# Routing tokens between the second gates of layer 1 instead of behind them, and issuing the experts' down gathers one per step

## The chip, the cores and the metric

The kernel runs on all 8 cores of one Trainium2 chip, four cores on each of its two dies. Every core computes one batch row of 2048 tokens by itself; no data goes from core to core. The metric is the device time of the slowest core in microseconds (us), the median over runs.

## What is computed

Two decoder layers of width 1024 on `x` (8, 2048, 1024), and a last RMSNorm. Cut to what matters here:

```python
for l in range(2):
    xn = rmsnorm(x, attn_norm[l])
    # mixer: gated short conv branch + latent attention; then the two gates and w_o:
    merged = sigmoid(g_conv) * y_conv + sigmoid(g_mla) * y_mla
    x = x + merged @ w_o[l]
    hn = rmsnorm(x, ffn_norm[l])
    if l == 0:  x = x + swiglu(hn, w_gate, w_up, w_down)          # width 2816
    else:                                                         # mixture of experts
        logits = hn @ router                                      # 8 experts
        top_w  = softmax(top 2 of the logits)
        x = x + sum over the 2 experts of top_w * swiglu(hn, wg[e], wu[e], wd[e])   # width 1408
return rmsnorm(x, final_norm)
```

## The kernel before

**Layout.** The residual `XRES` lies transposed in SBUF, features on the partitions (8 chunks of 128) and 2048 tokens along the free axis, in fp32. Tokens go in four tiles t of 512. Almost all other SBUF data shares one arena of 145,440 bytes a partition whose views are laid over each other by stage. Each engine (TensorE as `pe`, ScalarE as `act`, VectorE as `dve`, GpSimd as `pool`, SyncE as `sp`) runs one straight list of instructions, and named semaphores hold them together; `pe_acc` (L627) issues every accumulating group of matmuls, so most matmuls carry its line.

**Stages.** For each layer: the mixer with attention, the convolution, the gates. Layer 0 then has its dense feed-forward stage, layer 1 a barrier, the routing, the experts, and the output.

**The gates** (`pe_gates`, `act_gates`, `dve_gates`, ordered by `gate_steps`). For tile t there are eight channel steps j. In one step TensorE does four groups: WGA and WGB (8 matmuls each), WCO and WMO (4 each), all of 512 columns. ScalarE takes two sigmoids, VectorE two multiplications and an addition into `MERGED`. Then come eight groups `wo` (8 matmuls each) of the output projection, and VectorE adds each to `XRES` (L1225, signal `mix_res`). In layer 0 the statistics and the normalization of the tile before are woven into these steps; in layer 1 nothing is.

**Routing** (`pe_route`, `act_route`, `dve_moe`). All three compute engines first drain and wait for each other (`barrier`); only then does SyncE load the constants CF (with a fp32 identity) and the router. For each tile: eight squares on ScalarE (L571), eight all-ones matmuls (L603), 32 small fp32 matmuls for the logits that hold the residual and stream the 8 columns of GR (router times gain), four matmuls that turn the rstd to token partitions (L840), eight normalizations on VectorE (L1091), the router's top 2 (`dve_route`, 15 dependent small ops), the positions in each expert's list (`pe_rank`, `dve_rank`), 32 bf16 transposes of the normalized tile (L855) copied to `HT` (L1009), and 32 fp32 transposes of the residual (L816) copied by ScalarE to `YS` (L999) and written to DRAM as `XD` by SyncE (L1823). GpSimd scatters the rows of `HT` to the expert lists `XG` with two indirect DMAs per 128 tokens (L1617). After the last tile, `dve_table` (71 dependent small ops, L1314 to L1326) lays the blocks out. When 66 of them are done, GpSimd gathers the first block's tokens (L1629).

**Experts** (`pe_moe`, `pool_moe`). There are 15 blocks, big ones of 512 tokens and small ones of 256 in turn. For each: gather and transpose the tokens, `up` in 11 steps f (gate and up, 16 matmuls, then silu L1033 and a multiplication L1513), `down`. GpSimd fetches the weights by indirect DMAs (L1624): gate/up in 3 pieces, each released by the step that frees its place, and down in 6 pieces, issued in one run when the down phase of the block two before is done. The weight buffers alternate between two slots; a piece whose expert is already in the slot has its indices out of bounds and is skipped. The down buffers lie over `XRES`.

**Output.** The experts' rows are gathered from DRAM (`YD`, L1685), weighted (L1540), normalized (L1041 to L1046, L1529) and written.

Of the kernel before, what the change touches and what calls it, by code (L numbers as in the profile page):

```python
# [40 lines left out]
    128, 136, 144, 152, 160, 168, 232, 236, 237, 301, 316, 331)  # L41
# [43 lines left out]
def stat_groups():  # L85

    out = []
    for l in LAYERS:
# [6 lines left out]
        if l == 0:  # L95
            out += [((l, "F", t), 8, D) for t in T4]
        else:
            out += [((l, "R", t), 8, D) for t in T4]
# [78 lines left out]
def gate_steps(l, t):  # L177

    g = ("F", t - 1) if l == 0 and t > 0 else None
    steps = []  # L180
    for j in range(KC):
        steps.append(("gate", j))
# [11 lines left out]
    return steps + [("wo", j) for j in range(KC)]  # L194
# [25 lines left out]
def build_nc():  # L220
# [8 lines left out]
    cf_d = din("cf", [128, C_END])  # L229
    cb_d = din("cb", [128, 384])  # L230
# [22 lines left out]
    with contextlib.ExitStack() as es:  # L253
# [58 lines left out]
        XN = [al.get([KC, TT], BF16)]  # L312
        SQ = [al.get([TT], BF16) for _ in range(2)]
        RS = al.get([TT], F32)
        cf_off = al.off
# [41 lines left out]
        al = Alloc()  # L357
        CF = al.get([C_END], F32)
        IDENTF = CF[:, 0:128]
        ROUT = al.get([KC, NE], F32)  # L360
        GR = al.get([KC, NE], F32)
        LG = al.get([6, 4 * NE], F32)
        SM = al.get([4, 4], F32)
        DM = al.get([16], F32)
        MASK = al.get([16 * NE], BF16)
        BASE = al.get([17, NE], F32)
        SLF = al.get([2, 16], F32)
        SLI = al.get([2, 16], I32)
        T64 = [al.get([8, 8], F32) for _ in range(3)]
        POS = al.get([8, 8], F32)  # L370
        PO = al.get([2, NE], F32)
        TV = al.get([27, NE], F32)
        ROWS = al.get([2, 16], F32)
# [3 lines left out]
        YIDX = al.get([2, 16], I32)  # L377
        EU = al.get([3, 32], F32)
        EUI = al.get([32], I32)
        COMB = al.get([4, 16], F32)  # L380
        SS = al.get([3, 16], F32)
        F1_SQ = [al.get([TT], BF16) for _ in range(2)]
        F1_RS = al.get([TT], F32)
# [4 lines left out]
        XS = [al.get([D], BF16) for _ in range(4)]  # L388
        gu_off = al.off
        GUR = [al.get([NF * 2 * D], BF16) for _ in range(2)]  # L390
        assert al.off <= ARENA_BYTES, al.off
# [4 lines left out]
        al = Alloc(gu_off + 14 * 4096)  # L396
        HNT = [al.get([KC, TT], BF16) for _ in range(2)]
        HT = [al.get([D], BF16) for _ in range(8)]
        assert al.off <= ARENA_BYTES, al.off
# [9 lines left out]
        SQ_OF = {"R": F1_SQ}  # L409
        RS_OF = {"kv": RS, "q": RS, "R": F1_RS}  # L410
# [129 lines left out]
        def barrier(eng, works=True):  # L540

            if works:
                eng.drain().then_inc(stage_end.sem, 1)
# [284 lines left out]
        def pe_route(pe):  # L828
            pe.wait_ge(rout_g.sem, rout_g[0])
            for t in T4:  # L830
# [12 lines left out]
                if t > 0:  # L843
                    pe_rank(pe, t - 1)
# [1095 lines left out]
```

## Time and profile before

| | us |
|---|---|
| median of 3 runs (lowest, highest) | 2881.22 (2878.95, 3156.16) |
| the profiled execution | 2863.29 |
| its span on core 1, the slowest | 2861.7 |
| spans of cores 0 to 3 | 2826.6 to 2861.7 |
| spans of cores 4 to 7 | 2787.5 to 2795.6 |
| TensorE busy in the span (core 1) | 2430.5 (85%) |
| VectorE, ScalarE, GpSimd busy | 1079.7, 868.8, 369.4 |
| mean granted TensorE clock, core 1 | 0.922 of full |

A time of the table is from one profiled execution, except for the first line. A span runs from a core's first to its last instruction. The busy share of an engine says how long it worked, not whether anything waited for it; that stands in the chain of waits. The granted clock has two levels here, 1.00 (2.4 GHz) and 0.50 (1.2 GHz).

### The profile page before, as it was taken

What the parts mean: (1) busy time and instruction counts of PE and PEld (TensorE: products, weight loads), DVE (VectorE), ACT (ScalarE), POOL (GpSimd) and SP (SyncE); (2) the same over time, 40 slices, a digit from 0 to 9 for tenths busy, and PEclk for the clock granted to TensorE, in tenths of its full rate; (3) what the DMA queues carried; (4) which work ended last, traced back from release to release, by engine and by line L of the source; (5) the groups of instructions that cost most, each with busy time, mean ns of one, the idle gap of its engine ahead of it and who ended that gap; (6) DMA issues with size and microseconds to landing.
All of it is one profiled execution on the core that took longest, in us unless ns stands there. A gap on an engine that the chain in (4) does not pass through costs nothing.

```text
span 2861.7 us, 36358 instructions; the slowest of 8 cores (2787.5 to 2861.7 us)
## 1 busy us (share of the span) xinstructions
PE 2430.5 (85%) x11908; PEld 1193.6 (42%) x11908; DVE 1079.7 (38%) x1725; ACT 868.8 (30%) x1605; POOL 369.4 (13%) x431
## 2 busy tenths in 40 slices
PE   4778899999999999778889999863899999999940
PEld 1333344444444444233334444652455545545520
DVE  5754054444234134665426333224112221222236
ACT  2577921233110101367861111332121111112112
POOL 1000001011010110000000000014223222222022
PEclk8899999999999999889999999656999999999975
DMA  8886997996442330245995200124855345435158
GB/s 194 122 117 86 119 159 120 120 106 86 64 49 34 41 38 12 63 106 126 217 196 120 42 15 1 50 100 174 223 144 176 100 137 151 153 94 151 38 195 311
DMA packets 156866, 325.56 MB, mean 114 GB/s; under 512 B 65936, under 2 KB 76560, under 8 KB 150544
## 3 DMA queue, kind: packets, MB, share of 16 engines
q0 software_dynamic: 112128, 198.60, 38.6%
q1 hardware_dynamic: 44560, 124.64, 15.0%
q8 instruction: 105, 1.72, 0.2%
q14 instruction: 73, 0.60, 0.1%
HBM read 424.72 MB, written 138.67 MB: 197 GB/s over the span
## 4 chain that ended last, share of the span: by engine, by line
PE 75%; DMA 9%; issue 5%; DVE 5%; ACT 4%; another core or an unknown queue 2%; ACTq 0%; SPq 0%; POOL 0%; DVEq 0%; POOLq 0%
PE PS L627 66%; DMA XG<-ARENA 4%; PE PS L704 3%; PE PS L688 3%; DMA out<-ARENA 2%; ACT ARENA L939 1%; PE PS L603 1%; PE PS L816 1%; DVE ARENA L1164 1%; ACT ARENA L1023 1%; DMA YD<-ARENA 1%; DMA XRES<-xT 1%; ACT ARENA L571 1%; DVE ARENA L1091 1%
## 5 line engine op out<-in xcount | busy, mean ns | idle before, releaser
L627 PE MATMUL PS<-ARENA 128*128 128x512 bf16 (+2 forms) x8272 | 1741.3, 370 | 113.0 <-DVE ARENA L1513 35.9
L627 PEld LDWEIGHTS PS<-ARENA 128*128 128x128 bf16 (+1 forms) x8272 | 812.1, 99 | 992.5 <-issue 195.2
L939 ACT ACTIVATE ARENA<-PS 128x512 bf16<-128x512 f32 (+3 forms) x640 | 303.1, 531 | 73.5 <-PE PS L691 32.0
L704 PE MATMUL PS<-ARENA 128*128 128x512 bf16 (+3 forms) x640 | 235.4, 369 | 85.1 <-ACT ARENA L939 83.6
L1033 ACT ACTIVATE ARENA<-PS 128x512 f32<-128x512 f32 (+1 forms) x165 | 82.0, 498 | 592.0 <-PE PS L627 547.0
L1513 DVE TENSOR_TENSOR ARENA<-ARENA,PS 128x512 bf16<-128x512 f32 (+1 forms) x165 | 92.9, 564 | 407.2 <-PE PS L627 292.2
L688 PE MATMUL PS<-ARENA 96*128 96x512 bf16 (+3 forms) x640 | 232.1, 371 | 4.7 <-DVE ARENA L1132 4.1
L627 PE MATMUL PS<-XRES,ARENA 128*128 128x512 bf16 x1012 | 222.6, 381 | 13.5 <-DVE ARENA L1523 7.1
L975 ACT ACTIVATE ARENA<-PS 128x512 f32<-128x512 f32 x128 | 75.9, 597 | 308.1 <-PE PS L627 299.2
L990 ACT ACTIVATE ARENA<-PS 128x512 f32<-128x512 f32 x88 | 52.5, 597 | 363.4 <-PE PS L627 363.4
L1217 DVE TENSOR_TENSOR ARENA<-ARENA,PS 128x512 f32<-128x512 f32 x128 | 87.7, 688 | 189.1 <-PE PS L627 176.9
L704 PEld LDWEIGHTS PS<-ARENA 128*128 128x128 bf16 x640 | 64.5, 101 | 218.0 <-issue 195.0
L627 PEld LDWEIGHTS PS<-XRES,ARENA 128*128 128x128 bf16 x1012 | 99.1, 98 | 132.3 <-issue 18.2
L1474 DVE TENSOR_TENSOR ARENA<-ARENA,PS 128x512 bf16<-128x512 f32 x88 | 60.6, 688 | 242.4 <-PE PS L627 237.9
L1523 DVE COPY ARENA<-PS 128x512 f32<-128x512 f32 x92 | 63.6, 692 | 210.6 <-PE PS L627 187.9
L1091 DVE SCALAR_TENSOR_TENSOR ARENA<-XRES,VECS,ARENA 128x512 bf16<-128x512 f32 x128 | 87.5, 746 | 81.4 <-ACT ARENA L595 81.2
L571 ACT ACTIVATE ARENA<-XRES 128x512 bf16<-128x512 f32 x128 | 75.9, 624 | 138.2 <-PE PS L603 106.5
L1171 DVE TENSOR_TENSOR ARENA<-PS,ARENA 64x512 bf16<-64x512 f32 x64 | 44.1, 689 | 194.3 <-ACT ARENA L949 192.9
L1483 DVE TENSOR_TENSOR XRES<-XRES,PS 128x512 f32<-128x512 f32 x128 | 88.0, 687 | 63.0 <-PE PS L627 63.0
L1624 POOL DMA_INDIRECT XRES<-wd_e,ARENA x90 | 89.5, 994 | 172.2 <-PE PS L627 151.4
L1583 POOL DMA_DIRECT2D WGUB<-wgu_e x88 | 45.7, 520 | 492.8 <-DMA WGUB<-wgu_e 429.9
L603 PE MATMUL PS<-ARENA,ONESB 128*128 128x512 bf16 x168 | 70.3, 443 | 34.4 <-ACT ARENA L571 29.7
(129 smaller groups left out, 1502.8 us busy)
## 6 DMA issues: line engine op xcount, KB each, us to landing
WGUB<-wgu_e POOLq DMA_DIRECT2D x88, 512.0 KB, 9.5
XG<-ARENA SPq DMA_DIRECT2D x33, 1024.0 KB, 10.6
YD<-ARENA SPq DMA_DIRECT2D x46, 512.0 KB
ARENA<-XND SPq DMA_DIRECT2D x16, 1024.0 KB, 10.1
XRES<-xT SPq DMA_DIRECT2D x4, 2048.0 KB, 13.0
XND<-ARENA SPq DMA_DIRECT2D x8, 1024.0 KB, 10.3
ARENA<-w_in POOLq DMA_DIRECT2D x4, 2048.0 KB, 31.3
XD<-ARENA SPq DMA_DIRECT2D x16, 512.0 KB
```

The lines of the kernel that those rows point to most:

```text
L571: act.activation(out=SQ_OF.get(st, SQ)[no % 2], in_=stat_src(g, i), func=AF.Square).then_inc(squared.sem, 1)
L603: pe.matmul(PS[7][:], lhsT=ONESB[:], rhs=SQ_OF.get(g[1], SQ)[SQ_NO[g, i] % 2], start=i == 0, stop=i == n - 1, skip_group_check=True).then_ ...
L627: last = pe.matmul(out, lhsT=lhsT, rhs=rhs, start=i == 0, stop=i == n - 1, skip_group_check=True)
L688: mm = pe.matmul(bank[:, c0:TT], lhsT=KT[0:96, h, kc * 128:(kc + 1) * 128], rhs=QT[0:96, (8 * t + h) % Q_SLOTS, c0:TT], start=True, stop=k ...
L704: pe.matmul(PS[3 + h % 2][:, c0:TT], lhsT=V[:, kc, h // 2, 64 * (h % 2):64 * (h % 2) + 128], rhs=PT[n % 4][:, c0:TT], start=kc == 0, stop= ...
L939: act.activation(out=PT[n % 4][:, c0:TT], in_=PS[n % 3][:, c0:TT], func=AF.Exp, scale=SCALE).then_inc(prob.sem, 1)
L1033: act.activation(out=M_SG[no % 2][:, 0:w], in_=PS[2 * (no % 2)][:, 0:w], func=AF.Silu).then_inc(m_silu.sem, 1)
L1091: dve.scalar_tensor_tensor(out=out, in0=XRES[:, k, tsl(t)], scalar=vcol(col), in1=RS_OF.get(st, RS_A), op0=ALU.mult, op1=ALU.mult).then_in ...
L1217: dve.tensor_tensor(out=G_SG[i], in0=G_SG[i], in1=PS[bank][:], op=ALU.mult).then_inc(gate_mul.sem, 1)
L1483: dve.tensor_tensor(out=XRES[:, j, tsl(t)], in0=XRES[:, j, tsl(t)], in1=PS[4 + no % 2][:], op=ALU.add).then_inc(ffn_res.sem, 1)
L1513: dve.tensor_tensor(out=HMID[:, f, 0:w], in0=M_SG[no % 2][:, 0:w], in1=PS[2 * (no % 2) + 1][:, 0:w], op=ALU.mult).then_inc(m_hid.sem, 1)
L1624: return pool.indirect_dma_start(out=dst, out_offset=None, in_=src[:, :], in_offset=bass.IndirectOffsetOnAxis(ap=col, axis=0), bounds_chec ...
```

## The change

Routing of tile t - 1 goes into the gates of tile t of layer 1 (t = 1 to 3); only tile 3 is routed behind the gates. The barrier, the squares, the all-ones statistics, the normalization of the transposed tile and its bf16 transposes are gone. Instead:

- **Logits** (`pe_logit`, `pe_turn`): 8 fp32 matmuls hold GR (8 columns) and stream the residual's 512 tokens; ScalarE copies the 8 rows, four small matmuls turn them, VectorE copies them (`dve_logit`).
- **Residual** (`pe_quarter`, `act_quarter`): the fp32 transposes are issued two at a time ("quarters" of 128 tokens by 256 features) between the groups of the gates, into PS[7], and ScalarE copies each to a token tile `XR`, of which there is one for tiles 0 to 12. SyncE writes it to XD.
- **Statistics and normalization** (`act_stat`, `dve_token`): ScalarE squares the token tile with an accumulated sum, then Ln and Exp on one column; VectorE multiplies the token tile by the rstd and the gain row `GAINB` straight into `HT`.
- `dve_route`, `pe_rank` and `dve_rank` stand between the `wo` groups. GpSimd's scatters wait for `token`.
- SyncE loads the constants during the gates (`routing_constants`), the identity and the gain as inputs of their own; the arena's small views move.
- **Down gathers**: each of the six waits until step q of the block named `beside` is done.

```diff
+        if l == 1 and t > 0 and j == 0:
+            steps.append(("logit", t - 1))
+        if l == 1 and t > 0 and j in (2, 4, 6):
+            steps.append(("token", 4 * (t - 1) + j // 2 - 1))
...
+        if l == 1 and t > 0:
+            if j % 2 == 1:
+                steps.append(("stat", 4 * (t - 1) + j // 2))
+    for j in range(KC):
+        steps.append(("wo", j))
+        if l == 1 and t > 0 and j in (0, 1, 4):
+            steps.append({0: ("token", 4 * t - 1), 1: ("route", t - 1), 4: ("rank", t - 1)}[j])
+    return steps
 
...
+        XS = [view(o, [D], BF16) for o in (1024, 5120, 9216, 13312)]
...
+        XR = [view(o, [D], F32) for o in (86016, 53248, 57344, 61440)]
+        HT = [view(o, [D], BF16) for o in (w1_off + 16384, w1_off + 22528, sq_off, sq_off + 2048)]
...
+                        if l == 1 and t > 0:
+                            if j == 0:
+                                pe_logit(pe, t - 1)
+                            else:
+                                pe_quarter(pe, 16 * (t - 1) + 2 * j)
...
+                        if l == 1 and t > 0 and j == 0:
+                            pe_turn(pe, t - 1)
...
+        def pe_quarter(pe, n):
+
+            i, x = quarters[n]
+            if x == 0:
+                pe.wait_ge(mix_res.sem, mix_res[1, i // 4, KC - 1])
+            if n < 48 and n % 16 == 0:
+                pe.wait_ge(logit.sem, logit[n // 16])
+            elif n < 48:
+                pe.wait_ge(xt_sb.sem, xt_sb[quarters[n - 1]])
+            elif n < 54:
+                pe.wait_ge(merged.sem, merged[1, NT - 1, KC - 1])
+            elif n % 2 == 0:
+                pe.wait_ge(xt_sb.sem, xt_sb[quarters[n - 5]])
+            ps = quarter_ps(n)
+            for k in range(2):
+                mm = pe.transpose(ps[:, k * 128:(k + 1) * 128], XRES[:, 2 * x + k, i * 128:(i + 1) * 128], IDENTF)
+            mm.then_inc(xt_ps.sem, 1)
+
+        def pe_logit(pe, t):
+
+            if t == 0:
+                pe.wait_ge(rout_in.sem, rout_in[3])
+                pe.wait_ge(rout_g.sem, rout_g[0])
+                pe.wait_ge(logged.sem, logged[GROUPS[-1]])
+            else:
+                pe.wait_ge(rank.sem, rank[t - 1, 4])
+            pe.wait_ge(mix_res.sem, mix_res[1, t, KC - 1])
+            pe_acc(pe, PS[7][0:NE, :], [(GR[:, k, :], XRES[:, k, tsl(t)]) for k in range(KC)]).then_inc(logit_t.sem, 1)
+
+        def pe_turn(pe, t):
+
+            pe.wait_ge(logit_sb.sem, logit_sb[t])
+            for b in range(4):
+                mm = pe.matmul(PS[7][:, b * NE:(b + 1) * NE], lhsT=LT8[0:NE, b * 128:(b + 1) * 128], rhs=IDENTF[0:NE, 0:NE],
+                               start=True, stop=True, skip_group_check=True)
+            mm.then_inc(logit_ps.sem, 1)
 
         def pe_rank(pe, t):
             if t > 0:
                 pe.wait_ge(rank.sem, rank[t - 1, 4])
...
         def pe_route(pe):
...
+            pe_logit(pe, NT - 1)
+            for n in range(16):
+                pe_quarter(pe, 16 * 3 + n)
+                if n == 3:
+                    pe_turn(pe, NT - 1)
             pe_rank(pe, NT - 1)
+            pe.wait_ge(xt_sb.sem, xt_sb[15, 3])
...
+        def act_logit(act, t):
+            act.wait_ge(logit_t.sem, logit_t[t])
+            act.copy(out=LT8[0:NE, :], in_=PS[7][0:NE, :]).then_inc(logit_sb.sem, 1)
+
+        def act_quarter(act, n):
+            i, x = quarters[n]
+            if x == 0 and 0 < i <= 12:
+                act.wait_ge(xd_out.sem, xd_out[i - 1])
+                act.wait_ge(token.sem, token[i - 1])
+            if n == 48 + 4:
+                act.wait_ge(gate_ps.sem, gate_ps[1, NT - 1, KC - 1, 3])
+            act.wait_ge(xt_ps.sem, xt_ps[i, x if n < 48 else x // 2 * 2 + 1])
+            act.copy(out=xr_of(i)[:, 256 * x:256 * x + 256], in_=quarter_ps(n)).then_inc(xt_sb.sem, 1)
+
+        def act_stat(act, i):
+
+            t, b = i // 4, i % 4
+            if t > 0 and b == 0:
+                act.wait_ge(scat[(t - 1) % 2].sem, scat[(t - 1) % 2][t - 1, 7])
+            act.wait_ge(xt_sb.sem, xt_sb[i, 3])
+            act.activation(out=HT[b], in_=xr_of(i), func=AF.Square, accum_out=TS[:, 0, i:i + 1]).then_inc(tok_sum.sem, 1)
+            act.wait_ge(tok_sum.sem, tok_sum[i])
+            act.activation(out=TS[:, 1, i:i + 1], in_=TS[:, 0, i:i + 1], func=AF.Ln, bias=EPS, scale=1.0 / D
+                           ).then_inc(tok_log.sem, 1)
+            act.wait_ge(tok_log.sem, tok_log[i])
+            act.activation(out=TS[:, 2, i:i + 1], in_=TS[:, 1, i:i + 1], func=AF.Exp, scale=-0.5).then_inc(tok_rs.sem, 1)
+
...
+            act_logit(act, NT - 1)
+            for b in range(4):
+                for x in range(4):
+                    act_quarter(act, 16 * 3 + 4 * b + x)
+                act_stat(act, 12 + b)
+            act.wait_ge(route.sem, route[NT - 1, 12])
...
+        def dve_logit(dve, t):
+            dve.wait_ge(logit_ps.sem, logit_ps[t])
+            dve.tensor_copy(out=LRAW, in_=PS[7][:, 0:4 * NE]).then_inc(logit.sem, 1)
+
+        def dve_token(dve, i):
+
+            dve.wait_ge(tok_rs.sem, tok_rs[i])
+            dve.scalar_tensor_tensor(out=HT[i % 4], in0=xr_of(i), scalar=TS[:, 2, i:i + 1], in1=GAINB, op0=ALU.mult, op1=ALU.mult
+                                     ).then_inc(token.sem, 1)
...
+                if (l, t) == (1, 0):
+                    dve.wait_ge(gate_ps.sem, gate_ps[1, 0, KC - 1, 3])
+                    dve.memset(BASE[:, 0, :], 0.0).then_inc(base_0.sem, 1)
+                    dve.wait_ge(rout_in.sem, rout_in[3])
+                    dve.tensor_tensor(out=GR, in0=ROUT, in1=VECS[:, 24:32].unsqueeze(2).to_broadcast([128, KC, NE]),
+                                      op=ALU.mult).then_inc(rout_g.sem, 1)
...
+            dve_logit(dve, NT - 1)
+            dve_route(dve, NT - 1)
+            for b in range(2):
+                dve_token(dve, 12 + b)
             dve_rank(dve, NT - 1)
+            for b in range(2, 4):
...
-            def down(b, before):
+            def down(b, before, beside):
+
                 z = SLOT[b]
                 if before is not None:
                     pool.wait_ge(y_ps.sem, y_ps[before, BLOCKS[before][2] - 1, 1])
                 for q, fs in enumerate(DN_PART):
+                    if beside is not None:
+                        pool.wait_ge(m_ps.sem, m_ps[beside, q, 1])
                     weights(DR[z][:, fs[0] * D:(fs[-1] + 1) * D], wd_e[q], WIDX[:, b:b + 1]).then_inc(dr_in[z][q].sem, 16)
...
+            pool.wait_ge(xd_out.sem, xd_out[15])
             gate_up(0, None)
-            pool.wait_ge(xt_ps.sem, xt_ps[15, 1])
-            down(0, None)
-            pool.wait_ge(ht_ps.sem, ht_ps[NT - 1, 3])
...
-                    down(after, before)
+                    down(after, before, big)
...
-                    down(small, big)
+                    down(small, big, small)
...
-            barrier(pe)
...
+            def routing_constants():
+                sp.wait_ge(conv_v.sem, conv_v[1, NT - 1, 3, 4])
+                sp.dma_start(out=GAINB, in_=gffn.to_broadcast([128, D])).then_inc(rout_in.sem, 16)
+                sp.wait_ge(gate_ps.sem, gate_ps[1, 0, KC - 1, 3])
+                sp.dma_start(out=ROUT, in_=router[0].rearrange("(c p) e -> p c e", p=128)).then_inc(rout_in.sem, 16)
+                sp.dma_start(out=IDENTF, in_=ident_d[:]).then_inc(rout_in.sem, 16)
+                sp.dma_start(out=CF, in_=cf_d[:]).then_inc(rout_in.sem, 16)
+
+            def residual(i):
+
+                sp.wait_ge(xt_sb.sem, xt_sb[i, 3])
+                sp.dma_start(out=XD[i * 128:(i + 1) * 128, :], in_=xr_of(i)).then_inc(xd_out.sem, 16)
 
```

## Rows read from the trace of the kernel before

**Rows 1.** Spans and mean granted TensorE clock of cores.

```profile
core 1: 2861.7 us, clock 0.922
...
core 5: 2795.6 us, clock 0.931
```

**Rows 2.** Core 1 by stretches: us, busy PE, PEld, DVE, ACT, POOL, clock, DMA, GB/s.

```profile
1609.60:1781.00 171.40, 166.24 (x768) 74.91 (x768) 66.06 (x96) 28.67 (x48) 0.00 (x0) 1.00 0.02 8
...
1795.90:1978.30 182.40, 114.77 (x584) 96.27 (x584) 55.04 (x207) 58.13 (x90) 30.89 (x32) 0.58 0.25 94
```

**Rows 3.** The same view of one tile of layer 0 gates.

```profile
551.34:610.31 58.97, 57.23 (x265) 25.73 (x266) 27.26 (x41) 17.73 (x28) 5.67 (x11) 1.00 0.94 120
```

**Rows 4.** Timeline of core 1: start, us, engine, line, tiles, count, idle before.

```profile
1781.05 13.97 PE L627 MATMUL PS<-ARENA 128*128 128x512 bf16 x64 [1.74 <-DVE ARENA L1221]
...
1795.13 0.69 DVE L1225 TENSOR_TENSOR XRES<-XRES,PS 128x512 f32<-128x512 f32 x1 [1.04 <-PE PS L627]
...
1953.45 0.96 DVE L1279 TENSOR_TENSOR ARENA<-ARENA,PS 128x8 f32<-128x8 f32 x4 [10.61 <-PE PS L825]
...
1956.55 0.22 DVE L1314 TENSOR_TENSOR ARENA<-ARENA 128x64 f32<-128x64 f32 x1
...
1978.33 0.99 POOL L1629 DMA_INDIRECT ARENA<-XG,ARENA  x1 [11.46 <-DVE ARENA L1314]
```

**Rows 5.** Timeline of core 5: last projection, first token gather.

```profile
1781.26 13.97 PE L627 MATMUL PS<-ARENA 128*128 128x512 bf16 x64 [1.74 <-DVE ARENA L1221]
...
1951.70 0.99 POOL L1629 DMA_INDIRECT ARENA<-XG,ARENA  x1 [11.03 <-DVE ARENA L1314]
```

**Rows 6.** Timeline of core 1, the output stage: statistic and row multiplications.

```profile
2775.76 1.06 ACT L1041 ACTIVATE ARENA<-ARENA 128x1024 bf16<-128x1024 f32 x1 [43.22 <-DVE ARENA L1540]
...
2776.95 2.67 DVE L1540 SCALAR_TENSOR_TENSOR ARENA<-ARENA 128x1024 f32<-128x1024 f32 x2 [1.29 <-DMA ARENA<-YD,ARENA]
...
2778.57 0.20 ACT L1046 ACTIVATE ARENA<-ARENA 128x1 f32<-128x1 f32 x1
```

**Rows 7.** Timeline of core 1 in the routing: fp32 matmuls and transposes.

```profile
1804.81 13.66 PE L627 MATMUL PS<-ARENA,XRES 128*128 128x8 f32 x64
...
1818.40 1.86 PE L840 MATMUL PS<-ARENA 1*128 1x1 f32 x8
...
1820.19 3.88 PE L816 MATMUL PS<-ARENA,XRES 128*128 128x128 f32 x16
...
1827.53 1.05 PE L816 MATMUL PS<-ARENA,XRES 128*128 128x128 f32 x8
```

**Rows 8.** Timeline of core 1, a small block of the experts.

```profile
2263.42 7.15 PE L627 MATMUL PS<-ARENA 128*128 128x256 bf16 x64
...
2264.61 0.38 ACT L1033 ACTIVATE ARENA<-PS 128x256 f32<-128x256 f32 x1 [19.73 <-PE PS L627]
...
2265.63 1.00 POOL L1624 DMA_INDIRECT XRES<-wd_e,ARENA  x1 [0.27 <-issue]
...
2273.92 13.81 PE L627 MATMUL PS<-ARENA 128*128 128x256 bf16 x112 [3.35 <-DVE ARENA L1513]
```

**Rows 9.** Groups of instructions, layer 0 gates: table loads.

```profile
L593 ACT ACT_TABLE_LOAD x3 | 3.8, 1283 | 4.8 <-PE PS L603 4.8
```

**Rows 10.** Stretches of the routing on core 1, columns as rows 2.

```profile
1804.80:1818.40 13.60, 13.60 (x65) 13.56 (x64) 5.39 (x8) 2.51 (x3) 0.00 (x0) 0.50 0.01 1
1827.50:1830.60 3.10, 2.19 (x20) 1.68 (x17) 0.00 (x0) 2.73 (x5) 0.00 (x0) 1.00 0.00 0
```

**Rows 11.** DMA issues: queue, count, KB each, median us to landing.

```profile
ARENA<-XD SPq DMA_DIRECT2D x16, 512.0 KB, 8.3
out<-ARENA SPq DMA_DIRECT2D x16, 512.0 KB, 5.8
```

**Rows 12.** Who waited for whom, core 1, routing: total, times, longest.

```profile
ACT ARENA L1009 <- remote: 15.3, 4, 4.9
```

**Rows 13.** Timeline of core 6, up phase of a small block.

```profile
2034.17 19.38 PE L627 MATMUL PS<-ARENA 128*128 128x256 bf16 x176
```

More of the change, by code:

```diff
@@ L761, in pe_gates @@
                         pe_acc(pe, PS[6][:], [(WMO[:, k, js], ATT[:, k, tsl(t)]) for k in range(4)]).then_inc(gate_ps.sem, 1)
+                        if l == 1 and t > 0 and j == 0:
+                            pe_quarter(pe, 16 * (t - 1) + 1)
+                    elif step[0] == "rank":
+                        pe_rank(pe, step[1])
                     elif step[0] == "wo":
@@ L975, in act_gates @@
                             act.activation(out=G_SG[i], in_=PS[3 * (j % 2) + i][:], func=AF.Sigmoid).then_inc(gate_sig.sem, 1)
+                            if l == 1 and t > 0 and j > 0:
+                                act_quarter(act, 16 * (t - 1) + 2 * j + i)
+                        if l == 1 and t > 0 and j == 0:
+                            for n in range(2):
+                                act_quarter(act, 16 * (t - 1) + n)
+                    elif step[0] == "logit":
+                        act_logit(act, step[1])
+                    elif step[0] == "stat":
+                        act_stat(act, step[1])
         def act_ffn(act):
@@ L1086, in dve_norm @@
                     dve.wait_ge(gate_ps.sem, gate_ps[l, t, KC - 1, 3])
-            else:
-                out, col, done = HNT[t % 2][:, k, :], 16 + l * 8 + k, hn
-                if t >= 2 and k == 0:
-                    dve.wait_ge(ht_ps.sem, ht_ps[t - 2, 3])
             dve.scalar_tensor_tensor(out=out, in0=XRES[:, k, tsl(t)], scalar=vcol(col), in1=RS_OF.get(st, RS_A), op0=ALU.mult,
@@ L1226, in dve_gates @@
                                           ).then_inc(mix_res.sem, 1)
+                    elif step[0] == "logit":
+                        dve_logit(dve, step[1])
+                    elif step[0] == "token":
+                        dve_token(dve, step[1])
+                    elif step[0] == "route":
+                        dve_route(dve, step[1])
+                    elif step[0] == "rank":
+                        dve_rank(dve, step[1])
+                if (l, t) == (1, 0):
[11 more added lines that the diff above has]
+                                     ).then_inc(token.sem, 1)
         def dve_route(dve, t):
-            pb = PS[4 + t % 2]
             def v3(i):
```

225 lines of the change are left out of this document (84 added, 141 removed).

## The prediction

> **What bounds the kernel now.** First the table of cores: core 1 is the slowest, and core 5, on the other die, ends 66 us sooner [rows 1]; the time is that of the slowest, so core 1's rows carry the sum. Then the table by stretches [rows 2]: the gates of layer 1's first three tiles take 171.4 us, a pitch of 57.15 us a tile, with TensorE busy 97% at the full clock; in the 182.4 us of routing behind them it is busy 63%, at a mean clock of 0.58. The same gates of layer 0 have a pitch of 58.97 us (551.34 to 610.31, edges read off the chain of waits, [rows 3]): eight statistics matmuls of 512 columns (1.7 us) are woven in there, and the table loads that ScalarE does for them cost TensorE nothing. The timeline ends this: the last output projection starts at 1781.05 and the first token gather at 1978.33 [rows 4], so **routing holds 197.3 us of core 1's path**; on core 5 it is 1781.26 to 1951.70, 170.4 us [rows 5].
>
> The profiled execution took 2863.3 us, 17.9 us under the median of 2881.2; I sum against 2863.3 and add the 17.9 at the end.
>
> **Part 1, what is left behind the gates.** Tiles 0 to 2 go into the gates of tiles 1 to 3; only tile 3 follows. I count from the start of the last output projection.
> - Projection: 14 us of matmuls, but VectorE now also does in it the token op, of a shape that takes 1.33 us (two in 2.67, [rows 6]), 13 routing ops and 11 rank ops. Rank takes 3.1 us (1953.45 to 1956.55, [rows 4]), so 0.28 us an op, and route 3.7 us. Eight additions of 0.69 us with 0.1 us between [rows 4], plus 1.5 + 3.7 + 3.1, and a start at 1.9 us: the residual is ready at 16.7 us instead of 14.8.
> - Logits: 8 matmuls fp32 with 8 columns held and 512 streamed. No row shows that shape. fp32 matmuls leave two records each (64 for 32, [rows 7]), so 16 records. Below: the bf16 pace of 512 columns, 64 in 13.97 us [rows 4], 0.22 each, gives 3.5 us. Above: a transpose of 128 columns, eight in 1.05 us [rows 7], 0.13 us, four times that and 16 times: 8.4 us. I take 6, the middle. The Trainium skill (FP8 and Floating Point Precision, TensorE Precision Notes) says true fp32 takes four passes through the array: by that the logits would be 6.9 us.
> - From 22.7 us ScalarE leads: a copy of the logits (0.9 with latency), then for four tiles four copies of 256 columns (0.38 each, [rows 8], 0.47 with waits) and a statistic. The statistic took 3.0 us with a table load (2775.76 to 2778.77, [rows 6]), so 1.7 without the load's 1.28 [rows 9]; I take 1.85. Four times 3.75 is 15: route may start at 39.
> - Route 3.7, two token ops 2.6, rank 3.1, two token ops 2.7, then the table as before, 21.8 us (1956.55 to 1978.33). The sum is 73 us. The 8 scatters start at rank's end and run under the table; so does the write of the last residual tile, for which the first weight gather now waits.
>
> **Core 1: 197.3 to 73, -124 us. Core 5: -97.** The barrier's drain and the constants' load go with it, as do the stats, the 32 normalizations (L1091) and the bf16 transposes.
>
> **Part 2, what the gates take on**, per tile, on TensorE unless covered:
> - logits 6; turning them back: 8 records took 1.86 us [rows 7] at the low clock; I take 1.0 at the full one.
> - 32 fp32 transposes. Sixteen took 3.88 us in a stretch at clock 0.50, 0.24 each, and eight took 1.05 us a little later at the full one, 0.13 each [rows 7, 10]. The gates run at the full clock, so 4.2 us; 7.8 if not.
> - rank's two matmuls and the wait for route: 0.6; the logits' wait for the last addition (ready 2.2 us after TensorE, less 1.7 us of gate matmuls in between): 0.6.
> - Tile boundaries. Channel step j is now 5.7 us long. After the fourth quarter's copy (5.5 us into an odd step) ScalarE does a statistic with a table load (8.6), VectorE the token op (10.0), ScalarE reloads the sigmoid table (1.28, [rows 9]), the sigmoid and the next copy end at 11.1. TensorE needs that copy at 10.3: a stall of 0.8 us, three times a tile, 2.4. The copy also waits until the residual tile's write has landed; the like write of 512 KB took 5.8 us in the median [rows 11], landing at 11.4 in place of 10.6 at worst, so nearly hidden. If it takes the 8.3 us of the reads, the stall is 4.0 us: that is my upper end, +29 us over nine boundaries; the lower end is no stall, -7.
>
> Sum 14.8 us a tile, **+44 for three**. POOL takes 24 of its 32 scatters here; its weight copies were done long before. SP's residual writes share its queue with two XND loads, each ahead of its need by a tile. Behind ScalarE's wait for a write stands the second sigmoid, and behind that VectorE's multiply: the 0.8 us contains them.
>
> **Part 3, late signals.** On core 1 ScalarE waits four times 3.8 us for "remote" during the scatter bursts, at most 4.9 [rows 12]; on cores 4 to 7 the same view has no such row. In the gates the burst falls on the logits' handshakes, TensorE to ScalarE and back, where TensorE has no other work. I charge three bursts at 4 us, **+12** (0 to +21, when both sides of a handshake are late).
>
> **Part 4, one down gather per step.** On core 1 a small block's up phase is 7.15 us, a gap of 3.35 and 13.8 more [rows 8]; on core 6 the same 176 matmuls run through in 19.38 us [rows 13]. The gap comes while POOL issues six down gathers and one more back to back, 1.27 us apart (1.00 and 0.27 idle, [rows 8]); both weight gathers that stand alone and bursts of four token gathers leave no gap. Those signals that arrive late are TensorE's own. The change puts a step between two: 1.76 us in a small block (19.38 over 11), twice that in a big one. If that cures it: 24.3 - 19.4 = 4.9 us, seven times, **-34**; otherwise 0. Behind the waits in POOL's queue is the next gate/up gather: released by the second step until now, it goes out behind the sixth, 10.5 us into a small block; its weights are read only after the rest of that block and its down phase. The small block's own down weights are all asked for by 10.5 us and read at about 21. Both are covered; if not, TensorE would wait there at most for the transfers' own time. I take the -34: the gathers that already go out one per released step are the nearest case, and they show no gap.
>
> **Sum:** -124 + 44 + 12 - 34 = -102, 2863.3 to 2761; with the 17.9, **2779 us** (-3.5%). Core 5 would come to 2795.6 - 97 + 44 = 2743, so core 1 stays the slowest.
>
> **Rivals.**
> - *The spacing cures nothing* (it doesn't do what it says): late signals come with any run of gathers, and 1.75 us is not far from 1.27. Against: the lone gathers. Then -68: **2813**.
> - *The weave is dear and the spacing idle*: writes at 8.3 us (+29), logits at the upper end (+2.4 four times), bursts +9. 2813 + 29 + 10 + 9 = **2861**; with the spacing working, 2827. For: one buffer for twelve tiles. Against: the DMA share of this stretch is 0.02 [rows 2].
> - *Slower: the clock falls in the gates.* In the routing stage 13.6 us of fp32 matmuls, TensorE busy 100%, ran at 0.50 [rows 10]: at 1.2 GHz, and the clock did not rise until something else came. If logits, turns and transposes bring the gates down, each us of their 171.5 us of bf16 work spent at the low clock costs another. From 102 us on (59% of it) nothing is gained; if all of it, 2779 + 171 = **2950**. The Trainium skill (TensorE: Matmul & The Clock Gate, Part 4) says a transpose doesn't count as TensorE being busy; by that rule the gates' clock could fall. Against: transposes are a tenth of the woven time and bf16 surrounds each pair; layer 0's interleaving kept its pace; only the logits' 6 us stand alone.
> - *Better*: no late signals in the gates and no boundary stalls: 2779 - 12 - 7 = 2760, with short logits 2750.
>
> **How the numbers follow.** Forecast 0.42, spacing idle 0.25, dear weave 0.15, clock 0.10, better 0.08. Two per cent, about what can be told from no change, is 57.6 us: 2824 to 2939. Faster by more: the forecast (0.40), most of idle spacing (0.17), better 0.08, together 0.65. Slower by more: the clock, and its lesser forms only in part, 0.10. The rest, 0.25, within. Range **2750 to 2861**: from the better case to the dear weave, leaving out the clock's 0.10 and as much again for the tails.
>
> **What would show it.** From the last projection's start to the first token gather: 73 us. The woven tiles' pitch: 72 us (57.15 + 14.8), 76 with late signals on core 1, at clock 1.00; 0.5 there would show the clock rival. Sixteen logit records in 6 us. Small blocks of 19.4 us without a gap on cores 0 to 3, or 24 with it. ScalarE waiting at quarter copies for XD writes would show the dear weave. What makes the whole wrong is a TensorE wait in the gates that I have in no list.

## The result and the profile after

| | before | after |
|---|---|---|
| median of four runs each, us | 2880.1 | 2741.8 |
| runs | 2869.5 to 2881.2 | 2739.9 to 2742.2 |
| profiled execution | 2863.3 | 2742.2 |
| slowest core of it | core 1, 2861.7 | core 3, 2740.5 |

The ratio is 0.9533, interval 0.9486 to 0.958: **4.7% faster**, 138 us. Forecast were 2779 (-3.5%) and 2750 to 2861; the time fell 8 us below that range. Of each four executions one ran with a die at a clearly lower clock: the two medians include it, the runs listed here and below, the ratio and its interval leave such executions out.

Spans of cores, columns as [rows 1]:

```profile
core 1: 2734.0 us, clock 0.946
...
core 3: 2740.5 us, clock 0.948
...
die 0 (median of its cores): 2732.6 us, clock 0.948
die 1 (median of its cores): 2729.9 us, clock 0.946
```

Before, core 1 was 66 us behind core 5 [rows 1]; now the dies end 3 us apart. Next core 1 by stretches, columns as [rows 2]: the gates of one woven tile, what is left of the routing, the experts.

```profile
1682.10:1753.00 70.90, 67.69 (x316) 30.93 (x315) 31.07 (x63) 31.42 (x57) 7.82 (x8) 1.00 0.16 61
1836.60:1891.10 54.50, 13.84 (x58) 6.80 (x58) 24.36 (x100) 11.61 (x34) 14.69 (x16) 0.62 0.30 116
1891.20:2634.80 743.60, 692.40 (x4020) 382.12 (x4020) 164.85 (x269) 128.78 (x226) 180.17 (x181) 0.98 0.53 149
```

The woven tile takes 70.9 us at the full clock, 13.8 more than before. TensorE is busy for 67.7 of them. The timeline of core 1's tail answers [rows 4, 7]:

```profile
1837.21 7.03 PE L648 MATMUL PS<-XRES,ARENA 128*8 128x512 f32 x16 [1.29 <-DVE XRES L1293]
...
1845.19 1.05 PE L886 MATMUL PS<-ARENA 8*128 8x8 f32 x8
...
1861.78 0.18 PE L895 MATMUL PS<-ARENA,CB 128*128 128x32 bf16 x1 [8.02 <-DVE ARENA L1352]
...
1891.07 0.99 POOL L1711 DMA_INDIRECT ARENA<-XG,ARENA  x1 [13.47 <-DVE ARENA L1403]
```

From the last additions' start (1823.9) to the first token gather are 67.2 us, from the projection's start 69.2. A small block of the experts, core 1, answers [rows 8]: no gap.

```profile
2164.39 19.38 PE L648 MATMUL PS<-ARENA 128*128 128x256 bf16 x176
```

Core 1's sum: gates 3 x 13.8 = +41.3; tail 197.3 to 69.2, -128; experts (first token gather to the output stage's first gather) 787.3 to 743.7, -43.6; output stage 96.1 to 99.1, +3: together -127.7. The slowest core is now another, 6.5 us behind, hence -121 between the profiled executions; the other 17 us of the 138 are discussed below. Of core 3's 6.5 us, 4.6 lie in its small blocks, four of which took up to 1.4 us too long.

### The profile page after: what moved, and what is told of

The parts are those of the page before. It is cut to its first block, busy times and chain, and to the rows that moved or that the text cites. A ratio compares the mean times of both kernels' runs of the same rounds, so it can differ in the third digit from the quotient of the medians.

```text
span 2740.5 us, 35767 instructions; the slowest of 8 cores (2724.8 to 2740.5 us)
## 1 busy us (share of the span) xinstructions
PE 2344.2 (86%) x11556; PEld 1111.5 (41%) x11556; DVE 1075.3 (39%) x1709; ACT 884.7 (32%) x1671; POOL 372.4 (14%) x431
## 4 chain that ended last, share of the span: by engine, by line
PE 72%; DMA 10%; ACT 5%; DVE 5%; issue 5%; POOL 1%; SPq 0%; ACTq 0%; DVEq 0%; POOLq 0%
PE PS L648 64%; DMA XG<-ARENA 4%; PE PS L725 3%; PE PS L709 3%; DMA out<-ARENA 2%; ACT ARENA L988 2%; DMA ARENA<-XG,ARENA 2%; PE PS L624 1%; DMA YD<-ARENA 1%; DVE ARENA L1232 1%; DMA XRES<-xT 1%; DMA ARENA<-TABD 1%; DVE ARENA L1159 1%; PE PS L922 1%; ACT ARENA L996 1%
## 5 line engine op out<-in xcount | busy, mean ns | idle before, releaser
L648 PEld LDWEIGHTS PS<-ARENA 128*128 128x128 bf16 (+1 forms) x8272 | 803.0, 98 | 950.1 <-issue 173.1
L648 PE MATMUL PS<-XRES,ARENA 128*128 128x512 bf16 (+1 forms) x1076 | 253.3, 396 | 12.3 <-issue 5.9
L1597 DVE TENSOR_TENSOR ARENA<-ARENA,PS 128x512 bf16<-128x512 f32 (+1 forms) x165 | 92.6, 563 | 360.6 <-PE PS L648 325.1
L648 PEld LDWEIGHTS PS<-XRES,ARENA 128*128 128x128 bf16 (+1 forms) x1076 | 105.2, 98 | 153.8 <-issue 41.1
L595 ACT ACTIVATE ARENA<-XRES 128x512 bf16<-128x512 f32 x96 | 57.6, 624 | 116.4 <-PE PS L624 100.2
L709 PEld LDWEIGHTS PS<-ARENA 96*128 96x128 bf16 x640 | 63.6, 99 | 48.8 <-issue 18.2
L922 PE MATMUL PS<-CB,ARENA 128*128 128x128 bf16 x368 | 30.0, 230 | 61.0 <-DMA ARENA<-XG,ARENA 47.5
## 6 DMA issues: line engine op xcount, KB each, us to landing
WGUB<-wgu_e POOLq DMA_DIRECT2D x88, 512.0 KB, 9.4
YD<-ARENA SPq DMA_DIRECT2D x46, 512.0 KB, 3.6
XD<-ARENA SPq DMA_DIRECT2D x16, 512.0 KB, 2.6
```

The lines of the kernel that those rows point to most:

```text
L648: last = pe.matmul(out, lhsT=lhsT, rhs=rhs, start=i == 0, stop=i == n - 1, skip_group_check=True)
L709: mm = pe.matmul(bank[:, c0:TT], lhsT=KT[0:96, h, kc * 128:(kc + 1) * 128], rhs=QT[0:96, (8 * t + h) % Q_SLOTS, c0:TT], start=True, stop=k ...
L1597: dve.tensor_tensor(out=HMID[:, f, 0:w], in0=M_SG[no % 2][:, 0:w], in1=PS[2 * (no % 2) + 1][:, 0:w], op=ALU.mult).then_inc(m_hid.sem, 1)
```

## The experiments

Theory A: rows of gathers issued back to back by GpSimd make TensorE's signals late on one die. Rival B: the late signals went with something else. Two terms below: a *hidden step* is VectorE's multiplication that ends one of the 11 steps of an `up` phase (L1597; L1513 in the kernel before), and *remote* stands in the profile for a wait whose end it puts down to no instruction or queue that it can name.

**1. Down gathers in a burst again.**

```diff
-                    down(after, before, big)
+                    down(after, before, None)
...
-                    down(small, big, small)
+                    down(small, big, None)
```

> The changed kernel with its down gathers issued back to back again, all else kept. Theory A (the bursts of down gathers make TensorE's signals late on cores 0 to 3): the experts stage of core 1, from the first token gather to the first gather of the output stage, goes back from 743.7 to about 787 us, the small blocks show a gap again, and the time is 2742 + 44 = 2786 us, up to 2804 if the 17.9 us between the profiled execution and the median of before come from the same signals. Theory B (the late signals went with something else: the barrier, the old routing stage, the placement of buffers, or the state of that die in the executions measured): the stage stays at 744 us and the time at 2742.

Measured: 2776.7, 2786.1, 2813.1 us. On this chip the affected die is cores 4 to 7; the spans of the profiled run:

```profile
core 1: 2734.5 us, clock 0.945
...
core 5: 2776.7 us, clock 0.942
...
core 7: 2811.4 us, clock 0.937
```

The other die stays at 2724 to 2735. The ratio to before is 0.967, interval 0.952 to 0.982, and overlaps the changed kernel's; the trace has to decide. Core 5's experts stage takes 789.4 us, core 7's 815. A small block on core 5, TensorE and then GpSimd:

```profile
2177.49 5.40 PE L648 MATMUL PS<-ARENA 128*128 128x256 bf16 x48
2184.10 1.91 PE L648 MATMUL PS<-ARENA 128*128 128x256 bf16 x16 [1.20 <-DVE ARENA L1597]
2190.57 13.78 PE L648 MATMUL PS<-ARENA 128*128 128x256 bf16 x112 [4.56 <-DVE ARENA L1597]
```

```profile
2178.43 1.00 POOL L1706 DMA_INDIRECT XRES<-wd_e,ARENA  x1 [15.04 <-PE PS L648]
2179.70 1.01 POOL L1706 DMA_INDIRECT XRES<-wd_e,ARENA  x1 [0.27 <-issue]
...
2184.77 0.99 POOL L1706 DMA_INDIRECT XRES<-wd_e,ARENA  x1 [0.27 <-issue]
2186.03 0.99 POOL L1706 DMA_INDIRECT ARENA<-WGUB,ARENA  x1 [0.27 <-issue]
```

The gap of before is back (1.20 and 4.56 us here). It begins inside a row of seven gathers 1.27 us apart (2178.4 to 2187.0) and ends 3.6 us behind it. Who waited for whom in core 5's experts stage (total, times, longest):

```profile
DVE ARENA L1597 <- remote: 57.5, 8, 16.3
ACT ARENA L1105 <- remote: 47.5, 8, 14.9
```

Core 1 in the same execution has no such row, and core 1 of the changed kernel one of 1.5 us in this stage. Theory A holds; B falls. Two limits: the changed kernel itself was not run on this chip (the other die beside it, and experiment 3, stand in for it), and the edit moves the gathers' transfers together with their issue, so no run here tells which of the two delays a signal.

**2. The kernel before, with the spacing alone.**

```diff
                 for q, fs in enumerate(DN_PART):
+                    if beside is not None:
+                        pool.wait_ge(m_ps.sem, m_ps[beside, q, 1])
```

> The kernel before with one edit: its down gathers one per step. Theory A: core 1's experts stage goes from 787 to 744, the slowest core from 2880 to 2836, to 2818 if the 17.9 us belong to it; routing stays at 197 us on core 1. Theory B: 2880, and the small blocks of cores 0 to 3 keep their gap of 4 to 5 us.

Measured: 2821.5, 2822.7, 2823.3 us; the kernel before on the same chip 2862.8, 2868.2, 2897.3. Core 5 of the affected die needs 742.2 us for the experts, but still 192.6 for routing, counted from the last projection's first addition (core 1, on the other die, 168.5). So the spacing gains by itself: 45 us between the medians, ratio 0.981, though with a wide interval (0.966 to 0.996). **It also took the scatter here**: three runs within 2 us in place of three over 34. The 17.9 us between the profiled execution of before and its median were then most likely of this kind, not a constant.

**3 and 4. Only the small, only the big blocks spaced** (one of the two edits of experiment 1 each).

> The changed kernel with the big blocks' six down gathers back to back, the small blocks' still one per step. By my prediction only the burst in a small block's up phase costs TensorE time: 2742, experts stage 744 on core 1. If the big blocks' bursts cost as much as the small ones' did: 2742 + 8 bursts of 4.9 = 2781. Theory B: 2742.

> The changed kernel with the small blocks' six down gathers back to back and the big blocks' one per step. By my prediction (theory A, small bursts alone): core 1's experts stage at 744 + 34 to 44 = 778 to 787, the time 2776 to 2786, like the kernel with no spacing at all. Theory B: 2742.

Measured: 2746.4 and 2769.9 us (small spaced); 2773.6, 2776.9 and 2785.9 (big spaced). In the profiled executions (2746.4 and 2776.9), on core 5, from the first hidden step of a small block to the last: 17.0 to 18.9 us with the small ones spaced, 22.5 to 24.2 with only the big ones spaced. A clean one takes 17.4. Big blocks take 34.5 us in both, whatever their gathers do. So **the small blocks' burst carries the cost**: a big block's step lasts 3.5 us, twice a small one's, and is long enough to hide a late signal, as I read it. Not explained is the 2769.9 us of experiment 3, 28 us above the 2742 expected, with cores 6 and 7 at 2767 and 2768; that execution left no trace.

**5. The first burst taken apart.**

```diff
+            def one_per_half_step():
+                f, i = next(first)
+                pool.wait_ge(m_ps.sem, m_ps[0, f, i])
```

> The changed kernel, with the burst at the start of the experts stage taken apart too: the last 17 of its gathers (down weights of block 0, gate and up weights of block 2, the tokens of block 1, down weights of block 2) each wait for the next of TensorE's half steps in block 0, 1.76 us apart. Theory A (bursts of gathers make TensorE's signals late on one die): on that die the time from the first token gather to the fourth hidden step falls from 34 (core 1 of the changed kernel) to about 30 us, and in the second set of runs, where it was 37 to 47 us on cores 4 to 7, by more; on the other die nothing moves. The slowest core loses 3 us where the affected die was only little behind, up to 15 where it was far behind. Theory B (the start is late for want of data, not of signals): no change, or up to 5 us slower because block 2's weights are asked for 30 us later.

Measured: 2738.5, 2739.7, 2742.7, 2749.7 us: no gain in the time. First token gather to fourth hidden step is now 27.5 to 30.3 us on all eight cores, so block 0's late signals are gone, and yet no gain shows. What core 1 wins ahead comes back behind: from the first token gather to block 1's first hidden step it takes 90.9 us in the changed kernel and 90.8 here. Experiments 13 and 14 look at that wait.

**6 to 8. Prices in the gates**, one profiled execution each, read in tiles without late signals on cores 4 to 7.

```diff
-for k in range(KC)]).then_inc(logit_t.sem, 1)
+for k in range(KC if t == NT - 1 else 2)]).then_inc(logit_t.sem, 1)
```

> The changed kernel with 2 of the 8 logit matmuls in the gates of tiles 1 to 3 (the logits of tiles 0 to 2 cover a quarter of the features). If the 7.03 us for 16 records lie wholly on TensorE's path, the woven pitch falls from 70.9 to 70.9 - 0.75 x 7.03 = 65.6 us, 15.8 us in all. If they partly fill waits that are there anyway (for the turn, for the copies), it falls by less, and those waits show.

```diff
+            if i < 12:
+                act.activation(out=TS[:, 1, i:i + 1], in_=TS[:, 0, i:i + 1], func=AF.Square, scale=1.0 / D
...
+                act.activation(out=TS[:, 2, i:i + 1], in_=TS[:, 1, i:i + 1], func=AF.Square, scale=0.5).then_inc(tok_rs.sem, 1)
```

> The changed kernel with Square in place of Ln and Exp in the statistics of tokens 0 to 11 tiles (their scale is then not the reference's), so that ScalarE loads no table between sigmoids. By my prediction the pitch loses its boundary stall, measured at 0.49 us three times a tile: 70.9 to 69.4, 4.4 us in all. If the loads are wholly hidden: 70.9.

```diff
-            for k in range(2):
+            for k in (0, 1, 0, 1) if n < 48 else (0, 1):
```

> The changed kernel with each of the 96 transposes in the gates issued twice. By my prediction a transpose costs TensorE 0.11 us: 32 more a tile, +3.5 us, pitch 74.4, at granted clock 1.00. If transposes between bf16 matmuls begin to bring the clock down once there are twice as many (the clock rival), the stretch shows a clock under 1.00 and a pitch well over 75. If they are partly hidden by ScalarE's copies, less than +3.5.

The stretch of one woven tile in the three (core 5, core 4, core 7; columns as [rows 2]):

```profile
1674.40:1740.30 65.90, 62.53 (x304) 29.86 (x302) 31.11 (x63) 31.62 (x57) 7.82 (x8) 1.00 0.17 65
```

```profile
1677.10:1745.90 68.80, 67.06 (x316) 31.15 (x315) 30.89 (x62) 21.76 (x49) 7.82 (x8) 1.00 0.16 62
```

```profile
1685.00:1758.80 73.80, 71.22 (x348) 34.47 (x347) 31.11 (x62) 31.47 (x57) 7.81 (x8) 1.00 0.15 58
```

Against 70.9: -5.0 for three quarters of the logits (5.3 expected), -2.1 without table loads (1.5 expected; ScalarE's busy time fell by 9.7), +2.9 for 32 more transposes (3.5 expected), 0.09 us each, at clock 1.00. Logits and transposes lie on TensorE's path nearly in full; of the 9.7 us that ScalarE spends on the loads only 2.1 do. Where signals were late the prices are others. In experiment 6 the second and third woven tile took 65.7 to 66.1 us on cores 4 to 7, but 67.4 to 74.7 on cores 0 to 3; waits on core 3:

```profile
DVE ARENA L1312 <- remote: 19.7, 2, 12.1
...
PE PS L868 <- DVE ARENA L1312: 5.9, 1, 5.9
```

L1312 is VectorE's copy of the turned logits. That is the handshake my third part charged: it can be late, but was not in the execution profiled first. In experiment 8 six of the 24 woven tiles took 74.9 to 77.0 us, on cores 0, 1, 4 and 5, and in two of them (core 0's second, core 4's third) the granted clock fell:

```profile
1757.40:1834.30 76.90, 72.99 (x348) 35.22 (x347) 31.09 (x62) 31.54 (x57) 7.67 (x8) 0.98 0.14 56
```

There TensorE had waited 1.35 us (core 0: 1.05) for the late L1312, and then ran a stretch at 0.50; a similar wait of 1.4 to 1.5 us on cores 1 and 5 left the clock at 1.00. So a pitch over 75 us and a clock under 1.00, my sign of the clock rival, did show, but only in tiles with a late signal; the other 18 took 73.7 to 74.2 us at 1.00.

**9 and 11. A shorter tail, and the changed kernel beside it.** Experiment 5's kernel, with this in the tail:

```diff
+            for i in range(12, 16):
+                half_copy(dve, i, 1)
+                if i == 12:
+                    dve_logit(dve, NT - 1)
+                else:
+                    dve_token(dve, i - 1)
             dve_route(dve, NT - 1)
+            dve_token(dve, 15)
             dve_rank(dve, NT - 1)
```

> The kernel with the first block spaced, and tile 3's tail shared between two engines: ScalarE copies one half row of 512 columns out of PSUM, VectorE the other, and VectorE scales tokens 12 to 14 while ScalarE is at the next statistic instead of after the route. If ScalarE bounds this stretch (2.93 us a token tile: four copies of 0.30 and a statistic of 1.73), a tile falls to about 0.5 + 1.73 = 2.25, and three token ops of 1.33 leave the path: 4 x 0.7 + 4.0 = 6.8 us, so that the time from the last projection's additions to the first token gather goes from 67.2 to about 60.5 us, and the total to about 2734. Rival: TensorE's transposes or the table behind them lead, and two engines only move the wait: 67.

> The changed kernel itself, beside the other kernels on the same chip: 2742, and no die more than 10 us behind the other.

Measured: tail 62.3 us on core 1 instead of 67.2, -4.9. ScalarE's token tile now takes 2.36 us (timeline; a statistic starts at 1849.20 and at 1851.56):

```profile
1849.20 1.06 ACT L1090 ACTIVATE ARENA<-ARENA 128x1024 bf16<-128x1024 f32 x1
...
1850.84 0.57 ACT L548 COPY ARENA<-PS 128x512 f32<-128x512 f32 x1
1851.56 1.06 ACT L1090 ACTIVATE ARENA<-ARENA 128x1024 bf16<-128x1024 f32 x1
```

The first tile loses 1.84 us waiting for VectorE's half, which is most of the missing 1.9. The time: 2736.7 to 2750.7 (six runs, median 2739.6), ratio to before 0.9537 (0.9506 to 0.9568); the changed kernel 2742.3, 2754.4, 2756.9, ratio 0.9582 (0.9538 to 0.9625). The intervals overlap: 4.9 us are seen in the trace, not shown in the time. In two of its three runs the changed kernel missed its own forecast: 12 and 15 us over 2742, with cores 0 to 3 10 and 16 us behind the others.

**10 and 12. Two bursts of three in the small blocks.**

```diff
+                        step = q if BLOCKS[beside][2] == 4 else 4 * (q // 3)
+                        pool.wait_ge(m_ps.sem, m_ps[beside, step, 1])
```

> The changed kernel with a small block's six down gathers in two bursts of three (behind its steps 0 and 4) instead of one per step. Theory A1 (what hurts is gathers that follow each other 1.27 us apart, whatever their number): the experts stage on the affected die loses the same 42 us as with the burst of six and more, 2784. Theory A2 (it takes a long burst, as there were seven in a row before): 744 us, 2742. Between the two, the loss goes by the number in a row.

> The same kernel as in the run with two bursts of three down gathers, for which one undisturbed run gave 2768.8 us. A1 (gathers 1.27 us apart hurt whatever their number): experts stage on the affected die 785 us, time about 2784. A2 (only a long row hurts): 744 and 2742. By the number in a row (each burst of three leaves about half the gap that the row of seven left): 765 and 2765.

Experiment 10 has one time to compare, 2768.8, and settles nothing. Experiment 12 has five, 2748.6 to 2759.4, and experts stages of 763.6 (core 1) and 752.5 (core 3). A small block on core 1, TensorE and then the second row of gathers:

```profile
2174.22 15.88 PE L648 MATMUL PS<-ARENA 128*128 128x256 bf16 x144
2191.92 3.65 PE L648 MATMUL PS<-ARENA 128*128 128x256 bf16 x32 [1.81 <-DVE ARENA L1597]
```

```profile
2183.90 0.99 POOL L1706 DMA_INDIRECT XRES<-wd_e,ARENA  x1 [3.45 <-PE PS L648]
...
2188.93 0.99 POOL L1706 DMA_INDIRECT ARENA<-WGUB,ARENA  x1 [0.27 <-issue]
```

The edit did not make two rows of three: two gate and up gathers follow at once, so the rows are of three and five. In the trace the cost lies between A1 and A2: the seven small blocks lose 19 us on core 1, 12 on core 3, 9 and 7 on cores 0 and 2 (summed from first to last hidden step, against 121.7 us clean), where cores 4 to 7 lost 31 to 59 in experiment 1 with seven in a row. But that it goes with the number in a row is not shown. The ratio to before, 0.956 (0.950 to 0.962), is no worse than the changed kernel's in experiment 11, and gathers one per step lost as much in some executions: 19 and 17 us on cores 0 and 1 in experiment 8, 17 and 11 on cores 1 and 0 in experiment 14. In experiment 8 such gathers stood in rows again, of three and of five: each waits for a signal of TensorE, and when one is late the gathers behind it go out together.

**13 to 15. Block 1's tokens ahead of block 2's weights**, in the changed kernel and in that of experiment 9; experiment 15 is the latter unchanged.

```diff
+                if i == 0:
+                    tokens(small)
                 if after < NB:
                     gate_up(after, before)
-                if small < NB:
+                if 0 < i and small < NB:
                     tokens(small)
```

> The changed kernel with one edit: block 1's two token gathers are issued before block 2's three gate and up gathers. Theory D (block 0 is bound by its transfers: behind it TensorE waits 8.2 us on core 5 for block 1's tokens, which were asked for at 1907 and landed at 1947, behind the weights in the queue): that wait goes on the undisturbed die, so its cores end 8 to 11 us sooner, near 2727 at most; on the affected die late signals in block 0 fill the same time, it gains 0 to 8, and now sets the time, about 2735. Theory S (the late signals of block 0 alone make the difference between the dies): no core moves. A transfer rival: block 0's down weights land later instead, the wait moves to them, 2741.

> The kernel with the first block spaced and the tail shared, with the same edit: theory D expects the wait of about 11 us behind block 0 to go on both dies, 2738 to 2727. Theory S: 2738.

> The kernel with the first block spaced and the tail shared, again, for a comparison on the same chip: 2737 to 2740.

Core 6, behind block 0's up phase, in the changed kernel and then in experiment 13:

```profile
1957.23 1.01 PE L922 MATMUL PS<-CB,ARENA 128*128 128x128 bf16 x8 [10.86 <-DMA ARENA<-XG,ARENA]
```

```profile
1967.65 6.59 PE L648 MATMUL PS<-XRES,ARENA 128*128 128x512 bf16 x22 [2.41 <-DVE ARENA L1605]
1983.95 6.22 PE L648 MATMUL PS<-ARENA 128*128 128x256 bf16 x31 [9.71 <-DMA ARENA<-WGUB,ARENA]
```

The wait for block 1's tokens is gone, and one of 9.7 us for block 1's gate and up weights stands 27 us further on. That is the transfer rival in another place than I named. The DMA engines were full in both, in the changed kernel and then in experiment 13 (core 6, columns as [rows 2]; the DMA share is the last number but one):

```profile
1920.00:1950.00 30.00, 26.26 (x121) 11.72 (x120) 5.50 (x8) 4.78 (x8) 6.91 (x7) 1.00 1.04 247
```

```profile
1950.00:1985.00 35.00, 22.43 (x98) 9.90 (x99) 5.43 (x8) 1.07 (x2) 4.04 (x5) 0.87 1.00 254
```

Times: 2741.3, 2742.0, 2742.3, 2751.3 (13); 2740.3, 2740.4, 2747.6, 2754.5 (14); 2743.0, 2751.1 and 2767.9 (15, where 2737 to 2740 was expected). No version gains. **On a core without late signals the first two blocks seem bound by the volume of their transfers**: neither spacing nor order helped, and the DMA share is 1. No run changed the volume, so this is argued, not shown. Theory D would then be right about the bound; about the cure it was wrong. No version tried is shown to beat the changed kernel.

## Why the prediction was right and wrong

- **What failed.** The time fell below the range by three terms, all on late signals: the constant of 17.9 us added at the end (about 0 remained), the +12 for late signals in the gates (0), and the -34 for spacing (-43.6). Without the constant alone the range would have begun at 2732.
- **The bound and direction** were right: core 1's routing was the largest piece, and the saving is there.
- **Tail, -124: measured -128.** The total came within 4 us. Too dear was ScalarE's token tile, 2.93 us instead of 3.75: [rows 8] gave 0.38 a copy and I added waits, but four in a row took 1.20. Too cheap were the logits, 7.0 instead of 6; too dear the last projection, whose last addition ended at 15.2 us instead of 16.7. So the 4 us are what is left of errors both ways. On an undisturbed die the step was worth less, 170.4 to 69.2, as worked out for core 5.
- **Gates, +44: measured +41.3** (13.8 a tile for 14.8). Logits 7.0 (6); turn 1.05 (1.0); the transposes 0.09 to 0.11 each instead of 0.13; boundary stalls 0.49 instead of 0.8 us (six waits, 2.9 us, in two tiles; all that the table loads cost is 2.1 a tile, experiment 7). The write of 512 KB that I took at 5.8 or 8.3 us [rows 11] landed in 2.6 in the median (the profile page's list of DMA issues: `XD<-ARENA SPq DMA_DIRECT2D x16, 512.0 KB, 2.6`), so the dear weave never came near. The fp32 logits' 16 records took 7.03 us, at a granted clock of 1.00 (1837.2 to 1844.2). The Trainium skill (FP8 and Floating Point Precision, TensorE Precision Notes) has true FP32 in four passes through the array, by which I had 6.9 (32 times the 0.218 us of a bf16 matmul is 7.0): the trace agrees, and I should have taken that value instead of a middle between two distant bounds.
- **Late signals in the gates, +12: measured 0** on core 1. This is one of the failing steps: I took a cost seen behind the old scatters for one that comes each time. The mechanism exists (experiments 6 and 8, and core 7 of experiment 1 with woven tiles of 72.5 and 72.3 us), but not in every execution.
- **Spacing, -34: measured -43.6.** The mechanism was right and the term mis-sized: one gap of 4.9 us stood for seven. From first to last hidden step the seven small blocks of core 1 took 164.0 us before, 121.7 after: 6.0 us each, 42.3 in all. Block 0 took another 9.4 before (7.1 between its hidden steps, 2.3 ahead of the first), which I put down to late signals too and did not count, and 8.9 us of that came back as a wait for transfers behind block 0 (its last hidden step to block 1's first: 23.4 us before, 32.3 after). Together -42.8, and -0.8 behind the last hidden step.
- **The 17.9 us added at the end: about 0 remained.** The profiled execution was the fastest of before; experiment 2's three runs without that scatter speak for late signals at their usual strength as the gap to the median, and I carried it over as if it were a constant. That nothing remained holds for the runs of the result; in experiment 11 the same kernel ran at 2742.3 in the profiled execution and at 2754.4 and 2756.9 beside it. So the small spread of the first runs owes something to luck.
- Sum of the misses against 2779: tail -4, gates -3, signals -12, spacing -10, the constant -18, against +3 in the output stage and +6.5 because another core is now the slowest: -37.5, by which 2741.5. The largest three all belong to one thing: late signals were under-counted as a cost of before and over-counted as a cost of after. My *better* case left the spacing's own size and the constant untouched, so the low end of the range, 2750, was too high.
- **Rivals.** *Spacing idle* fell with experiments 1 and 2. *The clock falls*: granted 1.00 in every woven tile of the changed kernel, and with twice the transposes (experiment 8) in 22 of 24, the other two behind a late signal. The Trainium skill (TensorE: Matmul & The Clock Gate, Part 4) says that a transpose does not count as TensorE being busy in the same way; embedded among bf16 matmuls, 64 a tile left it at 1.00 here wherever no signal was late. What kept 13.6 us of fp32 matmuls at 0.50 in the old routing [rows 10] was not tried.

Still open: why one die is affected and the other hardly. It was cores 4 to 7 on the chip of experiments 1 to 4 and cores 0 to 3 in the other sets of runs, the same in nearly all runs of the kernel before on a chip; in experiment 8 cores 4 and 5 had a late signal too. Nothing in these runs tells what makes a signal late; shown is only that gathers one per step make it rarer than rows of seven. In experiments 8 and 13 single small blocks of spaced kernels took up to 24.0 and 23.6 us between hidden steps instead of 17.4, so spacing is no full cure.

## What to carry over

Where cores with the same program differ by die, split the slowest core's path by stage against a good core first, size a repeating loss by the sum over all its places and not by one, and treat the gap between a profiled execution and the median as part of the mechanism, not as a constant. Before taking apart what delays the first block of a pipeline, look for the transfer that would be waited for next. Count the rows of gathers in the trace, not in the edit: gathers that each wait for a signal close up again when a signal is late.

## What was unexpected in the hardware

- A row of seven gathers 1.27 us apart on GpSimd cost a concurrent chain of 1.76 us TensorE steps 4.4 to 8.4 us a block on one die (experiment 1) and nothing on the other, in the same execution; rows of three and five cost 1.0 to 2.8 (experiment 12); one per step mostly nothing, but up to 2.8 a block on average in experiment 8. Chains of 3.5 us steps lost nothing in most blocks.
- The cost varied between cores of one die in one execution: experts stages of 769, 789, 796 and 815 us on cores 4 to 7 in experiment 1, against 738 to 744 on cores 0 to 3.
- The cost of a late signal is not only the wait: in experiment 8 a wait of 1.0 to 1.4 us of TensorE was followed in two tiles by a granted clock of 0.50 for a part of the tile; they took 76.7 and 77.0 us instead of 73.8.
- fp32 logits with 8 columns held ran at 0.44 us a record of 512 columns at the full clock, twice the time of a bf16 one, with two records a matmul.
